# Twelve MLP jobs of a group over three PSUM pairs, and weight folds behind the low-part differences

## What was changed

The twelve jobs of a group take pairs 0, 1 and 2 in turn instead of 0 and 1, on TensorE and at the readers (ScalarE's Relu, VectorE's residual). The three folds of a group are moved from before the differences of up jobs 0, 1 and 2 to behind them. In VectorE's order this is: difference 0, fold 0, difference 1, fold 1, split of the first down tile, difference 2, fold 2, difference 3. Layer 3 has no folds.

```diff
@@ -650,12 +650,12 @@
                             pe.wait_ge(hid_lo, t.next(hid_lo) + 2)
                         for i, (a, b) in enumerate(passes(w, U)):
                             for lo, hi in segments(n):
-                                mm = pe.matmul(pp[c][:, lo:hi], a[:, k * 512 + c * P:k * 512 + (c + 1) * P],
+                                mm = pe.matmul(pp[c + 1][:, lo:hi], a[:, k * 512 + c * P:k * 512 + (c + 1) * P],
                                                b[:, k, lo:hi], start=(k == 0 and i == 0), stop=(k == 3 and i == 2))
                     return mm
 
                 for c in range(2):
-                    take_pair(c)
+                    take_pair(c + 1)
                     part(c, range(3))
                 for c in range(2):
                     part(c, (3,)).then_inc(job_dve, 1)
@@ -669,14 +669,15 @@
                         first_jobs(w, (pp[0], pp[1]), n, (job_act, tile_used))
                         continue
                     for c in range(2):
-                        feature_job(w, KC, P, c * P, P, 256, H, n, c, tile_used if c else job_act)
+                        feature_job(w, KC, P, c * P, P, 256, H, n, (2 * half + c) % 3, tile_used if c else job_act)
                 for half in range(2):
                     w = tile()
                     if half == 0:
 
                         first_down(w, n)
                     for c in range(2 if half == 0 else 0, 4):
-                        feature_job(w, 4, P, c * P, P, 512, U, n, c % 2, tile_used if c == 3 else job_dve)
+                        feature_job(w, 4, P, c * P, P, 512, U, n, (4 * half + c + 1) % 3,
+                                    tile_used if c == 3 else job_dve)
                 if layer < 3:
 
                     for s in range(MOD_RING):
@@ -1323,7 +1324,8 @@
                             job(last=c == 1)
 
                             act.wait_ge(hid_full, t.next(hid_full))
-                            finish(act.activation(m_r[c][:, 0:n], pp[c][:, 0:n], ACT.Relu), pair_free[c])
+                            p = (2 * half + c) % 3
+                            finish(act.activation(m_r[c][:, 0:n], pp[p][:, 0:n], ACT.Relu), pair_free[p])
                             act.activation(u_hi[:, 2 * half + c, 0:n], m_r[c][:, 0:n], ACT.Square).then_inc(hid_hi, 1)
                     for half in range(2):
                         split()
@@ -1908,17 +1910,17 @@
                     for half in range(2):
                         split()
                         for c in range(2):
-                            if 2 * half + c < MOD_RING:
-                                ring_fold(2 * half + c)
                             dve.wait_ge(hid_hi, t.next(hid_hi))
                             dve.wait_ge(hid_full, t.next(hid_full) + 2)
                             dve.tensor_tensor(u_lo[:, 2 * half + c, 0:n], m_f[c][:, 0:n], U32[:, 2 * half + c, 0:n],
                                               ALU.subtract).then_inc(hid_lo, 1)
+                            if 2 * half + c < MOD_RING:
+                                ring_fold(2 * half + c)
                     for half in range(2):
                         split()
                         for c in range(4):
                             job(last=c == 3)
-                            residual(4 * half + c, n, c % 2, 1, last and layer < 3)
+                            residual(4 * half + c, n, (4 * half + c + 1) % 3, 1, last and layer < 3)
                 group(False)
                 with t.loop(HID // GRP - 2, f"mlp{layer}"):
                     group(False)
```

## The computation

```python
mod = silu(c) @ w_mod[l] + b_mod[l]            # 6 * 1024 numbers a layer; layer 0 has two vectors c
sh1, sc1, ga1, sh2, sc2, ga2 = split(mod, 6)
...
x = x + ga2 * (square(relu(modulate(rmsnorm(x), sh2, sc2) @ w_up[l])) @ w_down[l])
```

## Baseline

| | |
|---|---|
| median of 3 runs | 4056.66 us (4052.11 to 4063.92) |
| profiled execution, its own time | 4064.24 us |
| its span | 4062.2 us |
| TensorE matmul busy | 3663.4 us, 90% |
| VectorE busy | 2115.5 us, 52% |
| ScalarE busy | 1183.0 us, 29% |
| GpSimd busy | 239.0 us, 6% |
| chain that ended last | TensorE 57%, issue 25%, VectorE 12%, ScalarE 4% |

### Profiler output for the unedited kernel

One profiled execution on the slowest core, in us unless ns is written; L12 is line 12 of the kernel. 1 busy time (PEld: TensorE's weight loads), 2 busy tenths in 40 slices (PEclk: granted clock), 3 DMA queues, 4 the chain that ended last, 5 costly groups with the idle time before them and its releaser, 6 DMA issues.

```text
span 4062.2 us, 46458 instructions
## 1 busy us (share of the span) xinstructions
PE 3663.4 (90%) x17778; PEld 2864.5 (71%) x17778; DVE 2115.5 (52%) x2923; ACT 1183.0 (29%) x1474; POOL 239.0 (6%) x268
## 2 busy tenths in 40 slices
PE   8998888999999997789997888988999889889998
PEld 3766656788887765567885566776887557677787
DVE  6445334766656455356666455246666445344333
ACT  2234233211213243332223233223223233223222
POOL 0000000100100000000000000000000000000100
PEclk9988888999999988989998899999999899799999
DMA  7210100322221111114441011124443111122222
GB/s 312 80 42 32 49 28 21 119 110 103 98 109 69 63 42 52 45 68 153 163 163 71 21 54 53 63 93 157 164 156 114 38 44 63 43 93 83 94 96 99
DMA packets 51297, 357.35 MB, mean 88 GB/s; under 512 B 5840, under 2 KB 7504, under 8 KB 9552
## 3 DMA queue, kind: packets, MB, share of 16 engines
q1 hardware_dynamic: 36320, 261.11, 17.5%
q10 hardware_dynamic: 14832, 94.22, 6.3%
HBM read 353.21 MB, written 2.10 MB: 87 GB/s over the span
## 4 chain that ended last, share of the span: by engine, by line
PE 57%; issue 25%; DVE 12%; ACT 4%; DMA 1%; POOL 0%; ACTq 0%; DVEq 0%; POOLq 0%
PE pair L519 29%; PE pair L890 5%; PE pair L540 4%; PE pair L795 2%; DVE arena L1811 2%; PE pair L552 2%; PE pair L956 2%; PE pair L531 1%; PE pair L653 1%; DVE w_lo L1751 1%; PE pair L813 1%; PE pair L840 1%; PE pair L1020 1%; PE pair L912 1%; PE pair L1066 1%
## 5 line engine op out<-in xcount | busy, mean ns | idle before, releaser
L519 PE MATMUL pair<-h_hi,w_hi 128*128 128x512 f32 (+5 forms) x2048 | 704.7, 379 | 44.9 <-POOLq L2326 34.1
L519 PE MATMUL pair<-h_lo,w_hi 128*128 128x512 f32 (+5 forms) x2048 | 696.9, 375 | 0.0
L519 PE MATMUL pair<-h_hi,w_lo 128*128 128x512 f32 (+5 forms) x2048 | 694.6, 374 | 0.0
L1751 DVE TENSOR_TENSOR w_lo<-raw,w_hi 128x2048 fp32r<-128x2048 f32 x225 | 515.9, 2293 | 340.4 <-ACT w_hi L1216 337.9
L1216 ACT ACTIVATE w_hi<-raw 128x2048 fp32r<-128x2048 f32 x225 | 429.1, 1907 | 722.9 <-PE pair L519 646.8
L1767 DVE SCALAR_TENSOR_TENSOR x<-pair,mod,x 128x512 f32<-128x512 f32 (+1 forms) x408 | 271.7, 690 | 448.0 <-PE pair L519 429.3
L519 PEld LDWEIGHTS pair<-h_hi,w_hi 128*128 128x128 f32 (+2 forms) x2048 | 358.5, 188 | 125.4 <-issue 52.7
L519 PE MATMUL pair<-u_hi,w_hi 128*128 128x512 f32 (+3 forms) x1200 | 405.4, 375 | 37.0 <-DVE x L1767 19.8
L519 PEld LDWEIGHTS pair<-h_hi,w_lo 128*128 128x128 f32 (+2 forms) x2048 | 357.1, 188 | 74.7 <-issue 0.2
L519 PEld LDWEIGHTS pair<-h_lo,w_hi 128*128 128x128 f32 (+2 forms) x2048 | 358.4, 188 | 72.8 <-issue 0.3
L519 PE MATMUL pair<-u_hi,w_lo 128*128 128x512 f32 (+3 forms) x1200 | 400.7, 371 | 0.0
(11 more groups left out here) (284 smaller groups left out, 4864.5 us busy)
## 6 DMA issues: line engine op xcount, KB each, us to landing
raw<-in_wt_dram SPq DMA_DIRECT2D x226, 1024.0 KB, 4.8
arena<-in_modw_dram ACTq DMA_DIRECT2D x78, 1024.0 KB, 4.8
arena<-in_modw_dram SPq DMA_DIRECT2D x18, 1024.0 KB, 7.0
arena<-in_fconst_dram ACTq DMA_DIRECT2D x2, 2688.0 KB, 9.3
x<-in_xt_dram SPq DMA_DIRECT2D x1, 3072.0 KB, 16.4
arena<-in_brope_dram ACTq DMA_DIRECT2D x4, 640.0 KB, 3.9
out_dram<-x SPq DMA_DIRECT2D x1, 2048.0 KB, 7.2
arena<-in_headw_dram ACTq DMA_DIRECT2D x8, 208.0 KB, 2.4
```

Of the source, the lines that this page charges most:

```text
L519: mm = pe.matmul(pp[p][0:m, lo:hi], a[0:rows, k * width + c0:k * width + c0 + m], b[0:rows, k, lo:hi], start=(k == 0 and i == 0), stop=(k ...
L1751: dve.tensor_tensor(w_lo[slot][:], raw[slot][:], w_hi[slot][:].bitcast(F32), ALU.subtract)\
```

## Timing with the edit

The edit cost 0.54% of the run time.

The kernel became slower: 4078.73 us, median of five runs (4073.74 to 4088.99), against 4057.43 us before; ratio 1.0054, 95% interval 1.0035 to 1.0072. TensorE's work is the same; the chain's share of "issue" rose from 25% to 30%, but that share does not measure the loss (with the third pair alone it is 2%).

The account below looks back on a forecast made before the run. TensorE was taken to bound the MLP; layer 0 +21 us, layers 1 and 2 +13, layer 3 -8 and the first groups -4 gave +22 us on 4057.43 us, hence 4078 us, range 4055 to 4096 us.

Parts of the forecast that it names:

- The sum: Whole kernel: layer 0 +21 us, layers 1 and 2 +13, layer 3 -8, first groups -4; together +22 us.
- Strict order: VectorE, layer 2: fold 2 at about 2882.9 stands between differences 2 and 3, putting difference 3 to about 2888.4.
- Size of the wait: TensorE's wait for difference 3 in down: about 3.4 us a group in layer 0, 1.9 in layers 1 and 2.
- The third pair: TensorE's third down job: its residual wait, 19.8 us over 30 groups, goes; with pipeline drain 25 us in all.
- First groups: First groups: fold 2 ahead of difference 2 traded for a later split, a short pair wait lost; -4 us.
- The other side: VectorE's moved folds run undisturbed, difference 3 comes in time; near 4030 us; faster by over 0.3% has chance 0.14.

## Afterwards

### Why the prediction was right

The forecast was 4078 us, slower, and the median is 4078.73. The main cause of the measured loss is that VectorE, which works in program order, comes too late to the last of the four subtractions that make the low parts u_lo of a group (differences 0 to 3): between difference 1 and difference 3 it now runs a fold, a weight split, difference 2 and another fold. TensorE, whose first two down jobs need difference 3, stands in 21 of the 24 groups with folds: in all but the first of each layer, called steady below. The wait for u_lo rose from 12.7 to 43.9 us. That this is the cause was shown by taking one fold out of that stretch: with three pairs and only the last fold behind its difference, the wait was 4.5 us and the kernel took 4000.03 us; with the last two behind, 41.3 us and 4062.64 us.

**The sum.** The forecast set a loss of some 46 us from the folds (seven groups at 3.4, fourteen at 1.9, less 4 for the first groups) against 25 us saved by the third pair. By the medians the folds cost 53.6 us (4025.11 us with the third pair alone, 4078.73 us with both) and the pair saved 32.1 us (4057.2 to 4025.11 us). The direction and the mechanism of both terms were foreseen; each is about 7 us larger than forecast and the two errors cancel, so that the forecast hits the median within 1 us is luck. By layer, apart from those 4 us, the forecast had +21 us in layer 0, -8 in layer 3, which has no folds, and +13 in layers 1 and 2 together. The MLP stages (from the first to the last Square into u_hi of a layer) changed by +20.3, -8.6 and only +2.0 us. They sum to +13.7 us and leave out the late wait of each last group (3.4, 1.7 and 1.7 us); they come from single executions that are 9.5 us apart, where the medians are 21.3 us apart, so they cannot confirm the median to a few us.

**Strict order.** The forecast let difference 3 start as soon as fold 2, the fold between differences 2 and 3, was through. The rows of the changed kernel have it 0.23 us behind the fold, in a group of layer 2 with its input ready 2 us earlier (GpSimd done at 2906.05, difference at 2908.13). The Trainium skill, "PSUM — Partial Sum Buffer", section "Engine vs sequencer instructions", says that VectorE's queue is strictly first in, first out; the trace agrees, by that 0.23 us.

**Size of the wait.** The forecast gave 3.4 us a group in layer 0 and 1.9 in layers 1 and 2. Measured in the steady groups: 3.1 us (22.0 over seven) and 1.6 (10.9 over seven, in layer 1 as in layer 2), as idle time; in one group of layer 2 TensorE went on 1.69 us later than due, 1.53 of them idle. The forecast left difference 1 where it was. In layer 0 fold 0 delays it: with fold 0 alone put back ahead of its difference, the wait there fell from 3.1 to 2.3 us.

**The third pair.** The forecast took 25 us for the wait on the residual. With the third pair alone the kernel took 4025.11 us, 0.72% less than before (0.48% to 0.97%), and the MLP stages were 29.1 us shorter, so this term was 4 to 7 us too small. Whether the two parts are independent stays open. With the folds moved but only two pairs the kernel took 4113.91 us; the pair was then worth 35.2 us by the medians, which the scatter does not tell from 32.1, and 39.7 us of stage length. The wait for the residual was then 24.3 us instead of 19.8. That the late difference 3 and the split behind it delay the first residual there, for which the third down job waits, would explain this; it was not tried apart.

**First groups.** Forecast: 4 us less in all; their longer split wait was to be paid by a shorter wait for u_lo. The rows agree: in these groups the wait for w_lo rose by 9.0 us (8.9 to 17.9), the wait for u_lo (12.7 us) went entirely, and so did a pair wait of 0.2 us in each of three layers, 4.3 us less in all.

**The other side.** The rival in the forecast, folds undisturbed (4.0 us, in layer 0 7.0) and done in time, near 4030 us, did not come about. In a group of layer 2 the split took 2.82 us and fold 2 4.27 us where the kernel with only the last fold behind shows 2.29 and 3.61. Both longer rows overlap a square on GpSimd (2899.35 to 2900.58 and 2904.79 to 2906.05); the stretch, 0.53 + 0.66 us, is most of the 1.53 us that TensorE stood. That overlap is the cause of the stretch was not tried apart. The Trainium skill, "SBUF — State Buffer", section "Who interferes with whom", says that a VectorE instruction with two SBUF inputs contends with a GpSimd instruction that reads SBUF; the rows agree. In the steady groups of layer 0 the folds behind a difference took about 8.2 us; the last fold of the first group alone ran in 7.0.

### What to carry to other kernels

Filler work on an in-order engine belongs where that engine would idle, ahead of an instruction whose input is not there yet, and not where it pushes an instruction that the bottleneck engine waits for. What counts is the sum of all that stands between two such instructions against the time that the bottleneck brings along: here one fold between differences 1 and 3 fitted, and a second one did not. Behind or ahead is not the point: the fastest order measured, 4000.03 us against 4025.11 us with every fold ahead, has the last fold behind difference 2, where VectorE stood idle before the change (ahead of difference 3, 3.15 us in a group of layer 0 and 2.18 us in one of layer 2). 14.0 us of that gain lie in the MLP stages, mainly in the first groups of the layers; the rest stays open. A change of two parts is best timed part by part: the third pair alone brought 32 us by the medians (4057.2 to 4025.11 us), and the other part hid it.

### What the runs showed of the hardware

A wait for data can cost more than its own length, because TensorE's clock can fall behind it. Stretches of the changed kernel around one layer 0 group, in which TensorE stood from about 979.7 to 982.6 us: busy time of PE, PEld, DVE, ACT and POOL, then the granted clock, DMA share and GB/s.

```profile
976.00:982.00 6.00, 3.73 (x22) 2.98 (x20) 5.62 (x11) 1.08 (x1) 1.00 (x1) 1.00 0.58 228
982.00:985.00 3.00, 2.40 (x9) 2.11 (x10) 3.00 (x3) 0.00 (x0) 0.00 (x0) 0.74 0.00 0
985.00:988.00 3.00, 3.00 (x14) 2.56 (x13) 1.94 (x4) 0.00 (x0) 0.00 (x0) 0.69 0.60 232
988.00:994.00 6.00, 6.00 (x37) 5.30 (x36) 1.14 (x2) 0.00 (x0) 0.00 (x0) 1.00 0.14 59
```

Behind 2.86 us of idle time the clock went from 2.4 GHz to 1.2 GHz, seen as 0.74 and 0.69 in two stretches of 3 us, and back. Each of the seven late waits of layer 0 (2.9 to 3.4 us) was followed by such a drop: the stretch of 10 or 15 us that holds it shows 0.83 to 0.89. But the clock also fell where TensorE was busy throughout. This is a stretch of layer 0 before the change, where no steady group waited for u_lo:

```profile
930.00:940.00 10.00, 10.00 (x60) 9.01 (x58) 8.47 (x16) 1.91 (x1) 0.00 (x0) 0.83 0.28 105
```

So not all time at the low level is owed to waits. Over layer 0's stage the granted clock was 0.97 before, 0.96 after, 0.94 with the folds moved alone and 0.98 with only the last fold behind; at 1.2 GHz for the missing part, the step from 0.97 to 0.96 is about 11 us at the low level (2 x 0.01 x 553, from rounded clocks), an estimate of 5 to 6 us lost. The waits of about 1.6 us in layers 1 and 2 left the clock at 1.00 over the stage.
